# A gated conformer and gMLP decoder step: x on one queue, a bias spread by TensorE, and a new order of convolution, means and stores

### What does this kernel compute?

```python
h = rmsnorm(x, g_mix)
z = h @ w_in + b_in                       # GLU (2*1024) | u, v (2*1536) | gates (2*1024)
glu = a_lin * sigmoid(a_gate)
conv_in = concat([conv_prev, glu])        # 30 earlier rows in front
ya = silu(layernorm(depthwise_conv31(conv_in) + conv_b)) @ w_a_out
u, v = split(gelu(zb)); v = layernorm(v)
# per group of 192 channels: lower-triangular 128x128 mix over positions, plus a bias per position
mixed = einsum('gts,bnsgc->bntgc', tril(w_s), v) + b_s
yb = (u * mixed) @ w_b_out
x += (sigmoid(g_a) * ya + sigmoid(g_b) * yb) @ w_o
x += relu(rmsnorm(x) @ w_ff1)**2 @ w_ff2
x += sigmoid(rmsnorm(x) @ w_ple_gate + b) * (p @ w_ple)
return rmsnorm(x), conv_in[-30:], v[last chunk]
```

### What does the change do?

Seven things change.

- The second half of x is issued on SyncE's queue right behind the first half instead of on ScalarE's queue. The taps are issued behind weight chunk 3 and the state behind chunk 5, both behind chunk 2 before.
- The mixing bias `b_s` is no longer loaded as a 512 KB broadcast. One row of 4 KB is loaded, TensorE spreads it over the partitions with two products of 512 columns behind the 16th of its 20 warm-up products, and ScalarE copies it (times 1024) from PSUM into `gb`, where the mixes add to it.
- The window is stored by SyncE behind the v store at the end of the weight stream, not by ScalarE at the end of V. GpSimd copies it twice to get there, and VectorE waits for the store ahead of `gate_input(0)`.
- The mean of the convolution (`c_mean`) stands at tile 44, in front of the first mix, not at tile 49. Its subtraction goes in front of the mixes on VectorE, and the sum of the squares between mix 1 and mix 2. `c_var` stands at tile 51, not 53.
- `v_var` stands at tile 36, not 35.
- VectorE makes the low parts of the first split chunk before any tap, and puts two taps of two tiles behind them; the first group of taps was three before and four behind. What is left out moves behind the last early sum.
- Of the taps of tiles 3, 4 and 5, 16 of 31 stand ahead of v's inverse instead of 26; the copy of the state into `glu` moves behind the first early sums.

```diff
-WARM_UP = 20
+WARM_UP, BS_AT = 20, 16
+TAPS_BEHIND, STATE_BEHIND = 3, 5
...
-AUX_AT = {"v_mean": 31, "v_var": 35, "turn0": 42, "turn1": 42, "turn2": 43,
-          "mix0": 44, "mix1": 45, "mix2": 47, "mix3": 48, "c_mean": 49, "c_var": 53,
+AUX_AT = {"v_mean": 31, "v_var": 36, "turn0": 42, "turn1": 42, "turn2": 43,
+          "c_mean": 44, "mix0": 44, "mix1": 45, "mix2": 47, "mix3": 48, "c_var": 51,
...
             load_x(sp, 0)
+            load_x(sp, 1)
...
-                if c == PIECEWISE:
+                if c == TAPS_BEHIND:
                     sp.dma_start(taps[:, :, :], io["taps"]).then_inc(taps_loaded, 16)
+                if c == STATE_BEHIND:
                     sp.dma_start(state_rows, io["state"]).then_inc(hist_loaded, 16)
             sp.wait_ge(v_copied, 2)
             sp.dma_start(io["v"], v_kept[:, :, :]).then_inc(v_stored, 16)
+            sp.wait_ge(window_moved, 2)
+            sp.dma_start(io["window"], window_kept).then_inc(glu_stored, 16)
...
-            for _ in range(WARM_UP):
+            for n in range(WARM_UP):
+                if n == BS_AT:
+                    pe.wait_ge(bs_row_loaded, 16)
+                    for half in range(2):
+                        last = pe.matmul(acc[:, EARLY_BANKS + half, :], ones_d[0:1, :], bs_row[:, half * 512:(half + 1) * 512], start=True, stop=True)
+                    last.then_inc(bs_spread, 1)
                 pe.matmul(aux[:, 1, 0:P], ones_d[:, :], ones_b[:, :], start=True, stop=True)
...
-            load_x(act, 1)
+            act.dma_start(bs_row, io["bs_p"]).then_inc(bs_row_loaded, 16)
...
+            act.wait_ge(bs_spread, 1)
+            for n in range(2):
+                act.activation(gb[:, 2 * n:KB:3, 0:CHUNK], bs_rows[:, n:GROUPS:2, :], ACT.Copy, scale=float(D)).then_inc(bs_placed, 1)
+            for n, rows in enumerate((slice(0, P // 2), slice(P // 2, P))):
+                act.activation(gb[rows, 1:KB:3, 0:CHUNK], bs_rows[rows, n:GROUPS:2, :], ACT.Copy, scale=float(D)).then_inc(bs_placed, 1)
             root("norm1")
...
-                    act.dma_start(bs_p[:, :, :].rearrange("p g t -> p (g t)"), io["bs_p"].partition_broadcast(P)).then_inc(bs_loaded, 16)
...
-                if i == KB - 1:
-                    act.wait_ge(window_copied, 2)
-                    act.dma_start(io["window"], window_rows).then_inc(glu_stored, 16)
...
+            pool.wait_ge(window_copied, 2)
+            pool.wait_ge(tile_done, GATE_TILES[-1] + 1)
+            pool.tensor_copy(window_aside, window_rows).then_inc(window_moved, 1)
...
+            pool.wait_ge(m_done, KD)
+            pool.wait_ge(window_moved, 1)
+            pool.tensor_copy(window_kept, window_aside).then_inc(window_moved, 1)
...
-            dve.wait_ge(taps_loaded, 16)
-            taps_of((0, 1), 3)
             low_half(0, 0)
             low_half(0, 1)
-            taps_of((0, 1), 4)
+            dve.wait_ge(taps_loaded, 16)
+            dve.wait_ge(bs_placed, 4)
+            taps_of((0, 1), 2)
...
-            taps_of((0, 1), TAPS - 13)
-            taps_of((3, 4, 5), 14)
+            taps_of((0, 1), TAPS - 8)
+            taps_of((3, 4, 5), 10)
...
-            taps_of((3, 4, 5), 7)
+            taps_of((3, 4, 5), 3)
             inverse("v_var")
             dve.tensor_tensor(vt[:, :, :], vt[:, :, :], over_tiles(rstd[:, 0:N], KB), ALU.mult).then_inc(v_scaled, 1)
-            taps_of((3, 4, 5), TAPS - 26)
+            taps_of((3, 4, 5), TAPS - 18)
...
+            wait_aux(dve, "c_mean")
+            mean = aux_bank("c_mean")
+            dve.tensor_tensor(xa[:, :, :], conv[:, :, :], over_tiles(mean[:, 0:N], KD), ALU.subtract).then_inc(c_centred, 1)
             dve.wait_ge(u_done, KB)
             for q in range(4):
+                if q == 2:
+                    dve.wait_ge(c_squared, 1)
+                    sum_tiles(sq, N, KD, sq)
...
-                dve.tensor_tensor(gb[:, 3 * q:3 * q + 3:2, 0:CHUNK], parts[:, 0:4:3, :], bs_p[:, 2 * q:2 * q + 2, :], ALU.add).then_inc(mixed, 1)
+                dve.tensor_tensor(gb[:, 3 * q:3 * q + 3:2, 0:CHUNK], parts[:, 0:4:3, :], gb[:, 3 * q:3 * q + 3:2, 0:CHUNK], ALU.add).then_inc(mixed, 1)
...
-            wait_aux(dve, "c_mean")
-            mean = aux_bank("c_mean")
-            dve.tensor_tensor(xa[:, :, :], conv[:, :, :], over_tiles(mean[:, 0:N], KD), ALU.subtract).then_inc(c_centred, 1)
             gate_sum(GATE_TILES[1])
-            dve.wait_ge(c_squared, 1)
-            sum_tiles(sq, N, KD, sq)
...
             dve.wait_ge(v_stored, 16)
+            dve.wait_ge(glu_stored, 16)
             gate_input(0)
...
-GB_HIGH_AT, C_SQUARE_AT = 45, 49
+GB_HIGH_AT, C_SQUARE_AT = 45, 44
```

More of the change, by code:

```diff
@@ L91 @@
 AUX = {name: n for n, name in enumerate(
-    ["norm1", "v_mean", "v_var", "turn0", "turn1", "turn2", "mix0", "mix1", "mix2", "mix3",
-     "c_mean", "c_var", "norm2", "norm3", "norm4"])}
-AUX_AT = {"v_mean": 31, "v_var": 35, "turn0": 42, "turn1": 42, "turn2": 43,
-          "mix0": 44, "mix1": 45, "mix2": 47, "mix3": 48, "c_mean": 49, "c_var": 53,
+    ["norm1", "v_mean", "v_var", "turn0", "turn1", "turn2", "c_mean", "mix0", "mix1", "mix2", "mix3",
+     "c_var", "norm2", "norm3", "norm4"])}
+AUX_AT = {"v_mean": 31, "v_var": 36, "turn0": 42, "turn1": 42, "turn2": 43,
+          "c_mean": 44, "mix0": 44, "mix1": 45, "mix2": 47, "mix3": 48, "c_var": 51,
           "norm2": FIRST["F1"] + 3, "norm3": FIRST["G"] + 2}
@@ L278, in build @@
         vt, vsq = sb("vt", [KB, N]), sb("vsq", [KB, N])
-        v_tok, wm, bs_p = sb("v_tok", [C_B]), sb("wm", [GROUPS, CHUNK]), sb("bs_p", [GROUPS, CHUNK])
+        v_tok, wm = sb("v_tok", [C_B]), sb("wm", [GROUPS, CHUNK])
         ws, ws_prod = sb("ws", [KB, DEC_S, DEC_S]), sb("ws_prod", [KB, DEC_S, DEC_S])
@@ L303, in build @@
         window_rows = pe_out.rearrange("p k t -> p (k t)")[:, 0:2 * KD * HIST].rearrange("p (s k t) -> p s k t", s=2, k=KD)
+        window_cols = 2 * KD * HIST
+        window_aside = relu.rearrange("p k t -> p (k t)")[:, 0:window_cols].rearrange("p (s k t) -> p s k t", s=2, k=KD)
+        window_kept = gated[:, KB - KD:, :].rearrange("p k t -> p (k t)")[:, 0:window_cols].rearrange("p (s k t) -> p s k t", s=2, k=KD)
         a = conv
@@ L311, in build @@
         z, t_pe, x3_gained = xa, gated, gate_a
+        bs_row = prod[0:1, 0, :, :].rearrange("p g t -> p (g t)")
         acc = ctx.enter_context(nc.psum_tensor("acc", [P, BANKS, 512], F32))
         sums = acc[:, EARLY_BANKS:BANKS, :].rearrange("p b (k t) -> p (b k) t", t=CHUNK)
+        bs_rows = acc[:, EARLY_BANKS:BANKS, :].rearrange("p b (g t) -> p (b g) t", t=CHUNK)
         aux = ctx.enter_context(nc.psum_tensor("aux", [P, 2, 512], F32))
@@ L329, in build @@
         sig_done, lin_done, halo_made, glu_done = sem("sig_done"), sem("lin_done"), sem("halo_made"), sem("glu_done")
+        bs_row_loaded, bs_spread, bs_placed = sem("bs_row_loaded"), sem("bs_spread"), sem("bs_placed")
         conv_step, samp_conv = sem("conv_step"), sem("samp_conv")
@@ L355, in build @@
         v_copied = sem("v_copied")
-        v_stored, window_copied, glu_stored, y_stored = sem("v_stored"), sem("window_copied"), sem("glu_stored"), sem("y_stored")
+        v_stored, window_copied, window_moved, glu_stored, y_stored = sem("v_stored"), sem("window_copied"), sem("window_moved"), sem("glu_stored"), sem("y_stored")
         block = ctx.enter_context(nc.Block())
@@ L841, in _ @@
                 high_parts(HIGH_AFTER.get(FIRST["AO"] + i, []))
-            act.wait_ge(glu_stored, 16)
+            act.wait_ge(window_moved, 1)
             for i in range(1, KD, 2):
@@ L1044, in _ @@
             dve.tensor_scalar(h_16[:, :, :], h[:, :, :], F16_MAX, -F16_MAX, ALU.min, ALU.max).then_inc(h_16_done, 1)
-            dve.wait_ge(taps_loaded, 16)
-            dve.wait_ge(hist_loaded, 16)
-            dve.tensor_copy(glu[:, :, SAMP:SAMP + HIST], state_rows.rearrange("p (k t) -> p k t", k=KD)).then_inc(hist_placed, 1)
-            dve.wait_ge(hist_placed, 1)
             steps, last_step = {"n": 0}, {}
@@ L1107, in _ @@
                     early_sum(EARLY_TILES[2 * q - 2 + part])
+                if q == 1:
+                    dve.wait_ge(hist_loaded, 16)
+                    dve.tensor_copy(glu[:, :, SAMP:SAMP + HIST], state_rows.rearrange("p (k t) -> p k t", k=KD)).then_inc(hist_placed, 1)
             taps_of((0, 1), 3)
@@ L1147, in _ @@
             dve.wait_ge(samp_step, 2)
-            dve.wait_ge(bs_loaded, 32)
+            dve.wait_ge(bs_loaded, 16)
             dve.tensor_tensor(gb[:, :, CHUNK:], mixed_s[:, :, :], bs_s[:, :, :], ALU.add).then_inc(mixed, 1)
@@ L1170, in _ @@
                 parts = ps.rearrange("p (c t) -> p c t", t=CHUNK)
-                dve.tensor_tensor(gb[:, 3 * q:3 * q + 3:2, 0:CHUNK], parts[:, 0:4:3, :], bs_p[:, 2 * q:2 * q + 2, :], ALU.add).then_inc(mixed, 1)
+                dve.tensor_tensor(gb[:, 3 * q:3 * q + 3:2, 0:CHUNK], parts[:, 0:4:3, :], gb[:, 3 * q:3 * q + 3:2, 0:CHUNK], ALU.add).then_inc(mixed, 1)
```

(5 more changed lines are left out.)

### What did one profiled run look like?

The page is one execution under the profiler, slowest core; times in us unless marked ns, Lnnn a source line. Parts: engine busy times, 40 slices in busy tenths (PEclk is TensorE's granted clock), DMA queues, the critical chain, the costliest instruction groups (busy, mean ns, idle before and its releaser), DMA issues.

```text
span 289.8 us, 6698 instructions; the slowest of 8 cores (288.3 to 289.8 us)
## 1 busy us (share of the span) xinstructions
PE 278.7 (96%) x2634; PEld 271.8 (94%) x2634; DVE 253.9 (88%) x503; ACT 205.2 (71%) x413; POOL 95.0 (33%) x116
## 2 busy tenths in 40 slices
PE   8799999999899998999999999999999999999992
PEld 8798999999899998999999999999999999999991
DVE  1579999999999797989469989999999999994884
ACT  3446799997959725968057794867769688875383
POOL 1082355986690032001135460332625110120000
PEclk9999999999999999999999999999999999999999
DMA  6999999999999999999999999999999999997001
GB/s 163 314 331 326 344 338 325 325 254 353 318 331 347 304 341 343 339 297 335 326 344 325 292 337 338 327 334 310 343 337 330 330 339 329 347 345 294 0 2 75
DMA packets 13711, 87.16 MB, mean 301 GB/s; under 512 B 1648, under 2 KB 2416, under 8 KB 3824
## 3 DMA queue, kind: packets, MB, share of 16 engines
q1 hardware_dynamic: 12384, 84.51, 87.9%
q10 hardware_dynamic: 1296, 2.23, 2.9%
HBM read 85.13 MB, written 1.60 MB: 299 GB/s over the span
## 4 chain that ended last, share of the span: by engine, by line
PE 47%; DVE 34%; issue 6%; ACT 6%; POOL 3%; DMA 3%; DVEq 0%; POOLq 0%; ACTq 0%
PE acc L506 19%; PE acc L531 17%; DVE w_lo L1076 16%; PE acc L539 9%; DVE acc L1068 3%; DMA x<-x_in 3%; DVE halves L1273 3%; DVE relu L1278 2%; ACT vn L797 2%; DVE f L1153 1%; DVE vsq L1001 1%; DVE sq L1001 1%; ACT w_hi L705 1%; PE aux L586 1%; POOL h_hl L940 1%
## 5 line engine op out<-in xcount | busy, mean ns | idle before, releaser
L1076 DVE SCALAR_TENSOR_TENSOR w_lo<-weights_ring,w_hi 128x1024 f16<-128x1024 f32 x94 | 116.5, 1277 | 3.0 <-ACT w_hi L705 3.0
L705 ACT ACTIVATE w_hi<-weights_ring 128x1024 fp32r<-128x1024 f32 x94 | 93.6, 1045 | 10.0 <-PE acc L539 6.1
L506 PE MATMUL acc<-h,weights_ring 128*128 128x132 f32 (+1 forms) x608 | 71.1, 276 | 0.0
L506 PEld LDWEIGHTS acc<-h,weights_ring 128*128 128x128 f32 x608 | 70.0, 189 | 0.0
L1068 DVE SCALAR_TENSOR_TENSOR acc<-glu,pt,acc 128x128 f32<-128x128 f32 x145 | 38.3, 342 | 0.0
L531 PE MATMUL acc<-f_hl,w_hi 128*128 128x264 f32 x256 | 35.4, 290 | 0.2 <-DVE f L1153 0.2
L531 PE MATMUL acc<-xg_hl,w_hi 128*128 128x264 f32 x224 | 33.9, 293 | 0.1
L531 PEld LDWEIGHTS acc<-f_hl,w_hi 128*128 128x128 f32 x256 | 32.2, 189 | 0.4 <-POOL f_hl L963 0.4
L963 POOL TENSOR_TENSOR f_hl<-f,f_hl 128x264 fp32r<-128x264 f32 x16 | 19.1, 1195 | 34.1 <-ACT f L866 34.1
L531 PEld LDWEIGHTS acc<-xg_hl,w_hi 128*128 128x128 f32 x224 | 28.8, 189 | 0.3 <-DVE relu L1278 0.3
L736 ACT ACTIVATE prod<-glu,pt 128x128 f32<-128x128 f32 x90 | 28.8, 396 | 0.0
(11 more groups left out here) (153 smaller groups left out, 430.5 us busy)
## 6 DMA issues: line engine op xcount, KB each, us to landing
weights_ring<-weights_in SPq DMA_DIRECT2D x77, 1024.0 KB, 15.1
weights_ring<-first_tiles_in SPq DMA_DIRECT2D x4, 512.0 KB, 9.9
v_out<-v_kept SPq DMA_DIRECT2D x1, 792.0 KB, 18.6
wm<-ws_t_in ACTq DMA_DIRECT2D x1, 512.0 KB, 10.6
bs_p<-bs_p_in ACTq DMA_DIRECT2D x1, 512.0 KB, 19.5
x<-x_in SPq DMA_DIRECT2D x1, 324.0 KB, 4.2
x<-x_in ACTq DMA_DIRECT2D x1, 324.0 KB, 8.0
y_out<-m SPq DMA_DIRECT2D x1, 264.0 KB, 2.1
```

The source lines that it names most:

```text
L506: last = pe.matmul(bank(j, n), w, operand(k), start=k == 0, stop=k == depth - 1)
L705: act.activation(high, raw, ACT.Copy, scale=UP).then_inc(w_hi_done, 1)
L1076: dve.scalar_tensor_tensor(out=lower, in0=raw, scalar=UP, in1=high.bitcast(F32), op0=ALU.mult, op1=ALU.subtract).then_inc(w_lo_done, 1)
```

### What were the times without the change?

| | before |
|---|---|
| time, median of 3 runs | 291.63 us |
| time of the profiled execution | 291.53 us |
| its span on the slowest core | 289.8 us |
| TensorE busy | 278.7 us, 96% of the span |
| VectorE busy | 253.9 us, 88% |
| ScalarE busy | 205.2 us, 71% |
| GpSimd busy | 95.0 us, 33% |
| moved by DMA | 87.16 MB, mean 301 GB/s |

### Faster or slower?

Change in run time: +2.2%.

With the change the kernel takes 297.72 us (median of 4 runs, 297.42 to 298.0), against 291.57 us before. The ratio is 1.0221, with a 95% interval of 1.0195 to 1.0247: 2.2% slower. The profiled execution took 297.63 us with a span of 295.9 us on its slowest core.

What follows compares the result with a forecast made beforehand. TensorE, busy 96% of the span, was taken as the bound, so only its idle time could return: 1.8 us of waits for sums plus 0.5 us for a low part, start zero, 2.3 us less: 289.3 us, between 287.4 and 291.5.

Steps and rivals of the forecast that it cites:

- the earlier mean of the convolution: At tile 44: the convolution's sum, ready at 94.1 us, precedes TensorE's arrival, so the move should cost no wait.
- granted in full: Where the change acts, TensorE is busy 96% of the span and its clock is full; no clock loss was counted.
- a sum of zero: At the start: first tile 0.7 us later than 8.77, the 0.73 us wait for norm 1's sum gone; no gain expected.
- the wait of 0.73 us for norm 1's sum: At the start: TensorE's wait for norm 1's sum goes because x is complete sooner.
- a late row of the bias: In the warm-up: the bias row comes late while the window's store also lands late; together some 3 us added, 292.5 us.
- The waits of 0.8 us ahead of v's variance and of 0.5 us for the first low part: On TensorE: both waits, 0.80 us for a sum and 0.5 us for the first low part, were taken as gone.
- The wait of 0.96 us ahead of the convolution's variance: On TensorE: this wait for a sum was taken as gone, part of the 1.8 us from two sums.
- The window's store: Before the last stage: store behind v's lands after VectorE wants to begin; with a late bias row, some 3 us added.
- The 292.5 us given for that danger: Whole kernel's time if the window's store and the bias row both come late, adding some 3 us.

### Why was the prediction wrong?

Forecast were 289.3 us (287.4 to 291.5), 2.3 us less than before, from idle time of TensorE that the change gives back. Measured were 297.7 us, 2.2% more than before.

**The step that failed** was that the earlier mean of the convolution would cost no wait, since its sum was ready at 94.1 us in the kernel before and TensorE came to tile 44, where the mean now stands, only after that. Both times were taken from the old trace, and the same change moves both. On the median core TensorE reached tile 44 at 93.67 us instead of 96.03, and the sum was ready at 97.79 us instead of 94.16. TensorE, now made to want the sum ahead of the first mix, waited 4.17 us on each of the eight cores. **This wait, with the half clock behind it, is the main cause of the measured slowdown.** On the slowest core the first mix started 4.9 us late (100.9 us for 96.0) and the fourth 7.3 us late (113.1 us for 105.9), and the 2.4 us that came on between the two are the clock.

Other kernels show it. With 24 taps of the convolution put back ahead of v's inverse and nothing else, the wait vanished, and the median span of an undisturbed core fell from 293.4 to 290.35 us; with the bias also as before the same 24 taps took it from 292.6 to 289.1 us. With the mean alone put back behind the mixes it fell to 291.45 us: the sum was as late, and was waited for in shorter pieces.

**Why the sum was late** is not that the 24 taps take 6.2 us. They are done ahead of the sum in either order. The change takes them from ahead of v's inverse, where they had filled time in which VectorE waits for v's tiles, for v's mean and for ScalarE's squares. On a core whose start was not slowed VectorE was idle there for 1.97 us, and its multiplication by the inverse took 3.44 us, not 1.81. With the 24 taps put back neither is so, and the sum was ready at 94.08 us, against 97.59. These two, 3.6 us in all, account for the 3.5 us. The rest of the wait is that TensorE came to tile 44 2.5 us earlier (93.47 us for 95.94), less the 1.9 us by which the sum had been ready too early.

**Moving v's inverse forward was a gain that the late sum took back**; the prediction forecast it neither way. On the median core the inverse came 4.2 us earlier (78.91 us for 83.12), the multiplication by it ended 2.6 us earlier (83.36 us for 85.94), and TensorE reached the first transpose 2.2 us ahead. On the slowest core the multiplication ended at 85.83 us, as in the kernel before, but there the whole core had started 2.4 us late. Of the 4.2 us the multiplication gave back 1.6. Beside it GpSimd was adding products, on the slowest core from 82.07 to 84.16 us, and GpSimd's next addition then took 2.72 us for the 1.27 it took before the change. In the profiled executions of all eight kernels the multiplication took 3.37 to 3.44 us on the 26 cores on which it began inside an addition of GpSimd, and ended some 1.7 us behind the end of that addition; on the 38 cores on which it began just ahead of one it took 1.81 to 1.85 us. The Trainium skill, "SBUF — State Buffer", section "Who interferes with whom", calls the port that the two share "an exclusive lock"; the durations agree with that, but no run here moved GpSimd's work alone.

**The clock was not in the sum at all.** The forecast called it granted in full, as it was before the change. A new gap of four microseconds on TensorE changed that: the granted clock fell to 0.50 in the gap and stayed there for some 3 to 7 us. On the slowest core the stretch from the first transpose to the fourth mix lost 7.0 us (7.3 less 0.3), 2.8 us more than the wait itself (some 0.2 us of it the mean's product, which now lies in that stretch).

**The start was taken as a sum of zero**: the products of the bias were to move the first tile 0.7 us back, to about 9.5 us, and the wait of 0.73 us for norm 1's sum was to go. On five of eight cores that was near: the first tile began at 9.50 to 9.87 us and norm 1's product at 11.7 to 12.1 us, 12.03 before. That this came out so near is in part luck, as the bias was put at 1.5 us and its four records took 1.98 us. On the other three cores norm 1's product began 2.0 to 2.4 us late, and the time of the kernel is that of its slowest core. There the warm-up had taken 6.1 to 6.5 us for the 5.4 to 5.8 us of the five, the products of a single row ran behind it until 9.3 to 9.6 us, and after them the clock was 0.50 for about 3 us although TensorE never idled. The forecast named a late row of the bias as a danger, but it was not the row that was late: on all eight cores TensorE went from the warm-up to the bias without an idle time that the trace shows. The warm-up differs as much from core to core in the kernel before, where the first tile waits for its weights behind it. With the bias as before no core lost the clock there; the bias by TensorE costs 0.8 to 1.3 us on the median core and more on the slowest.

**What was right.** The waits of 0.8 us ahead of v's variance and of 0.5 us for the first low part went, and are 1.3 of the 2.2 us by which TensorE was ahead at tile 42 (88.59 us for 90.77). With the taps and the bias as before and the rest of the change in place, TensorE was 1.7 us ahead there and then waited 1.04 and 0.62 us for ScalarE, which was making v's normalised tiles from 86.02 us on, no earlier than before; that kernel took 291.86 us against 290.81. So the waits that the forecast counted were there to be had, but without the earlier inverse TensorE ran into ScalarE with what it had won. The wait of 0.96 us ahead of the convolution's variance was mis-sized: it stood in the trace of the slowest core, and none of the other seven cores of the same execution had it.

**The window's store** was no danger: issued at 256.5 us, it took 17.6 us to land, and VectorE's first input of the last stage came at 280.95 us, with no wait for it. (The 292.5 us given for that danger is 292.3 by the forecast's own terms, 289.3 and 3.) **x on one queue** worked: with the bias as before and the 24 taps moved or put back, norm 1's product started at 11.15 and 11.43 us (medians), 0.9 and 0.6 us early.

### What carries over to other kernels?

When a change moves a consumer forward and touches the order of work on the producer's engine, the two must be summed together: a "ready" time in the old trace, and the time at which the consumer comes for it, hold only if nothing ahead of either is moved. Work that is only reordered on one engine costs what it had filled: look for the waits that it covered. A gap on TensorE is priced with the clock behind it. And whatever is put behind the warm-up of an all-core kernel starts at a different time on each core, so a wait read on the slowest core should be looked up on the others before it enters a sum.

### What did the runs show of the hardware?

Products with one row on the contraction side kept TensorE "busy" in the profile, and its clock fell behind them as it falls behind idle time: 0.50 from 10.2 to 13.7 us on the slowest core. In the profiled executions of the three kernels with such products they began at 7.24 us or later on ten cores, and all ten lost the clock; they began at 7.09 us or earlier on fourteen, and one of them lost it, where the first weights were late as well. In the two kernels in which the same products had 128 rows, 127 of them zeros, one core of sixteen lost it, though they began as late as 9.43 us; that zeros would do was not expected. The warm-up was as long on ten of these sixteen cores as on the ten that all lost the clock, and on two of those ten (7.59 and 7.68 us) the bias also followed without a gap, and the clock stayed at 1.00. So at a late start it is the single row that makes the difference; the late start itself was not moved on purpose in any run.

A multiplication of 128x1584 elements on VectorE took 1.81 us when it began just ahead of an addition on GpSimd, and 3.4 us when it began 0.3 to 0.4 us behind the start of one. In the first case it is GpSimd's addition that takes longer: 2.34 us for the 0.73 us that the same 128x256 elements took where VectorE did not multiply. That the shared port is the reason is argued from these durations.
